# Memory stage of a decoder trunk: weights 16 to 33 loaded two units further ahead, halves of weights 32 and 33 in turn

### What is the reference?

```python
mem_k_prompt = jnp.einsum('bmd,lde->lbme', mem_prompt, w_xa_k).reshape(DEPTH, bp, N_MEM, XA_HEADS, XA_HEAD_DIM)
mem_v_prompt = jnp.einsum('bmd,lde->lbme', mem_prompt, w_xa_v).reshape(DEPTH, bp, N_MEM, XA_HEADS, XA_HEAD_DIM)
...
h = rmsnorm(x, norm_mix[l])          # then the first mixer:
proj = h @ w_in                      # 1024 x 6144, the columns of units 32, 33, ...
```

### What does the change do?

Units 16 to 31 now have four buffers as well: units with u % 4 of 2 and 3 go into x_in, which held the memory rows (transposed at the start of the kernel). The loads of units 16 to 33 wait for the low half of the unit four before instead of two before. ScalarE waits for tiles finished (mem_done) instead of the first matmul of the next tile. Both halves of units 32 and 33 are made in the loop's regular turn, after tiles 30 and 31.

```diff
-        EARLY = 16
+        EARLY = 32
         def raw_of(u):
             if u >= EARLY:
                 return w_raw[:, u % 2, :]
-            return w_raw[:, u % 4, :] if u % 4 < 2 else w_early[:, u % 4 - 2, :]
+            if u % 4 < 2:
+                return w_raw[:, u % 4, :]
+            return w_early[:, u % 4 - 2, :] if u < 16 else x_in[:, u % 4 - 2, :]
...
-            def load(src, kb):
+            def load(src, kb, back=1):
                 s, n = t.unit()
-                if not isinstance(n, int) or n > 1:
-                    sp.wait_ge(w_split[s], n - 1)
+                sp.wait_ge(w_split[s], n - back)
...
                 if u >= 4:
-                    sp.wait_ge(w_split[s], n - 2 if u < EARLY + 2 else n - 1)
+                    sp.wait_ge(w_split[s], n - 2)
...
             def pool_units(g, first):
-                columns(we, g * 256)
-                columns(we, g * 256 + P)
+                columns(we, g * 256, 2 if first else 1)
+                columns(we, g * 256 + P, 2 if first else 1)
...
                 act.wait_ge(*raw_arrived(u))
-                act.wait_ge(w_used[s], n)
+                if u == 34:
+                    act.wait_ge(w_used[s], n)
+                elif u >= 2:
+                    act.wait_ge(mem_done, u - 1)
                 copy(w_hi[:, s, :], raw_of(u), mw_hi_done)
...
-                if u < 31:
-                    w_hi_half(u + 2)
+                w_hi_half(u + 2)
...
             first_hi(KT - 1)
-            w_hi_half(33)
             memory_out(3)
             w_hi_half(34)
...
-                if u < 30:
-                    lo_of(u + 2)
+                lo_of(u + 2)
...
-                if u == 30:
-                    lo_of(32)
             natural(31)
             lo_half(1, KT - 1)
             dve.wait_ge(lo_ready, KT)
-            lo_of(33)
             lo_of(34)
```

More of the change, by code:

```diff
@@ L523, in _, with columns @@
             t = Tally()
-            def load(src, kb):
+            def load(src, kb, back=1):
                 s, n = t.unit()
-                if not isinstance(n, int) or n > 1:
-                    sp.wait_ge(w_split[s], n - 1)
+                sp.wait_ge(w_split[s], n - back)
                 sp.dma_start(w_raw[:, s].rearrange("p (k n) -> p k n", k=kb), src).then_inc(w_loaded[s], 16)
-            def columns(w, at):
-                load(w.rearrange("(k p) n -> p k n", p=P)[:, :, ds(at, P)], KT)
+            def columns(w, at, back=1):
+                load(w.rearrange("(k p) n -> p k n", p=P)[:, :, ds(at, P)], KT, back)
             def out_rows(w, chunk, kb):
```

### What did one profiled run look like?

One profiled execution on the slowest core, in us unless ns is written; L12 is line 12 of the kernel. 1 busy time (PEld: TensorE's weight loads), 2 busy tenths in 40 slices (PEclk: granted clock), 3 DMA queues, 4 the chain that ended last, 5 costly groups with the idle time before them and its releaser, 6 DMA issues.

```text
span 2294.9 us, 35274 instructions
## 1 busy us (share of the span) xinstructions
PE 2223.7 (97%) x14643; PEld 2124.8 (93%) x14643; DVE 1279.2 (56%) x1925; ACT 728.6 (32%) x1340; POOL 849.3 (37%) x437
## 2 busy tenths in 40 slices
PE   9989999999999999999999999999999999999997
PEld 9889999999999999999889889989988998999987
DVE  5654455333333337444595883686388368774456
ACT  5422011000000003322355652355255235342235
POOL 0015344344444434332213544453354444343321
PEclk9999999999999999999999999999999999999999
DMA  9531111111111113433212421332242124143332
GB/s 292 178 123 37 51 41 50 43 46 46 46 46 46 46 46 94 148 111 132 91 38 81 124 89 47 90 114 78 60 120 87 52 77 131 40 139 119 120 132 91
DMA packets 256712, 202.99 MB, mean 88 GB/s; under 512 B 7483, under 2 KB 239627, under 8 KB 255541
## 3 DMA queue, kind: packets, MB, share of 16 engines
q1 hardware_dynamic: 206302, 128.81, 19.3%
q10 hardware_dynamic: 50279, 72.35, 9.4%
HBM read 180.68 MB, written 21.14 MB: 88 GB/s over the span
## 4 chain that ended last, share of the span: by engine, by line
PE 79%; DVE 13%; ACT 4%; issue 2%; DMA 1%; ACTq 0%; DVEq 0%; POOL 0%; SPq 0%; POOLq 0%
PE acc L830 44%; PE acc L859 12%; PE acc L1153 5%; PE acc L1029 2%; PE acc L887 2%; PE acc L1300 2%; DVE bc L2572 1%; PE acc L1457 1%; PE acc L1452 1%; PE acc L1442 1%; PE acc L1267 1%; DVE xsq_sum L2278 1%; PE M L1281 1%; PE acc L1099 1%; PE acc L1205 1%
## 5 line engine op out<-in xcount | busy, mean ns | idle before, releaser
L693 POOL TENSOR_TENSOR w_hi<-w_raw,zero 128x1024 fp32r<-128x1024 f32 x147 | 292.1, 1987 | 1135.4 <-PE acc L830 791.3
L830 PE MATMUL acc<-h_hi,w_hi 128*128 128x344 f32 x2472 | 552.6, 332 | 13.4 <-DVE w_lo L2208 5.8
L830 PE MATMUL acc<-h_lo,w_hi 128*128 128x344 f32 x2472 | 526.4, 321 | 0.0
L830 PE MATMUL acc<-h_hi,w_lo 128*128 128x344 f32 x2472 | 524.0, 320 | 0.0
L830 PEld LDWEIGHTS acc<-h_hi,w_hi 128*128 128x128 f32 x2472 | 413.6, 189 | 35.6 <-issue 23.8
L830 PEld LDWEIGHTS acc<-h_lo,w_hi 128*128 128x128 f32 x2472 | 419.6, 190 | 0.0
L830 PEld LDWEIGHTS acc<-h_hi,w_lo 128*128 128x128 f32 x2472 | 414.4, 189 | 0.0
L696 POOL TENSOR_TENSOR w_lo<-w_raw,w_hi 128x1024 fp32r<-128x1024 f32 x147 | 390.3, 2655 | 11.5
L2270 DVE TENSOR_TENSOR x<-acc,x 128x1032 f32<-128x1032 f32 x144 | 177.0, 1231 | 280.1 <-PE acc L859 217.6
L2572 DVE SCALAR_TENSOR_TENSOR xb<-raw,prm,xb 128x1024 f32<-128x1024 f32 x48 | 95.9, 1999 | 111.5 <-ACT xb L1930 110.3
L1794 ACT ACTIVATE prob<-M,mx,nrstd 128x256 f32<-128x256 f32 x64 | 36.1, 565 | 172.4 <-DVE mx L2447 139.9
(11 more groups left out here) (396 smaller groups left out, 3923.8 us busy)
## 6 DMA issues: line engine op xcount, KB each, us to landing
w_raw<-in_w_in_even SPq DMA_DIRECT2D x48, 512.0 KB, 3.8
w_raw<-in_w_in_odd SPq DMA_DIRECT2D x41, 512.0 KB, 3.8
cache<-in_cache_mem_k ACTq DMA_DIRECT2D x16, 1024.0 KB, 7.8
cache<-in_cache_mem_v ACTq DMA_DIRECT2D x16, 1024.0 KB, 5.1
dec<-acs_rows ACTq DMA_DIRECT2D x32, 512.0 KB, 3.8
w_raw<-in_w_out_even SPq DMA_DIRECT2D x16, 512.0 KB, 3.6
w_raw<-in_w_xa_q SPq DMA_DIRECT2D x16, 512.0 KB, 4.0
w_raw<-in_w_xa_o SPq DMA_DIRECT2D x16, 512.0 KB, 3.3
```

What stands on the lines that cost most here:

```text
L693: pool.tensor_tensor(hi, raw_ap, zcol.to_broadcast([P, width]), ALU.add).then_inc(w_hi_done, 1)
L830: ins = pe.matmul(acc[a][:, n * 512:n * 512 + CH], wt[:, s, w], mv[:, k, n * CH:(n + 1) * CH], start=(k == 0 and j == 0), stop=(k == KT - ...
```

### What were the times without the change?

| | |
|---|---|
| median of 3 runs | 2296.94 us (2295.13 to 2298.24) |
| profiled execution | 2296.81 us, its span 2294.9 us |
| TensorE matmul (PE) busy | 2223.7 us, 97% of the span |
| VectorE (DVE) busy | 1279.2 us, 56% |
| ScalarE (ACT) busy | 728.6 us, 32% |
| GpSimd (POOL) busy | 849.3 us, 37% |
| chain that ended last | PE 79%, DVE 13%, ACT 4% |
| DMA | 88 GB/s over the span |

### What happened to the run time?

New time over old: 0.9941, so faster.

The changed kernel takes 2283.38 us (median of 4 runs, 2282.02 to 2283.76) against 2297.43 us of the kernel before (4 runs, 2295.13 to 2298.24): ratio 0.9941, 95% interval 0.9929 to 0.9953, about 14 us less. The span of the profiled execution went from 2294.9 to 2281.9 us, 13.0 us less. TensorE's busy time is 2219.6 us (97%) after 2223.7; the others are within 1 us of what they were.

The account below looks back on a forecast made before the run. TensorE was taken to bound the kernel, waiting for weights in the memory stage. Savings of 5.0 + 5.1 + 2.6 = 12.7 us, less 1 us for later waits, gave 2285.3 us, range 2281.0 to 2290.0.

Parts of the forecast that it names:

- The pace of the tiles: Memory stage, tiles 17 to 31: 3.54 us each falls to an estimated 3.15, saving about 5 us.
- The 5.3 us that the prediction read as TensorE's wait: Memory stage: TensorE stood 5.3 us for low halves, behind ScalarE's 5.0 us wait for loads issued two units ahead.
- ScalarE's dropped wait for the next tile's first product: Memory stage: dropped along with keeping four weights in flight; about 5 us saved over 14 tiles for both together.
- Unit 33's first product: Memory stage's end: weight 33's low half, made in its regular turn, is there at about 132.6 us, 5.1 us earlier.
- The half clock behind the gap: Behind the 4.59 us gap at the memory stage's end: without that gap roughly 2.6 us more come back.
- One microsecond was taken off for waits further on: After the memory stage: later waits swallow part of the shift, 1 us off the 12.7 us sum.
- The way in which it might have ended slower: Loads collide with key and value stores, added halves delay the input projection's last tiles: about 2298 us; slower 0.02.

### Why was the prediction right, point by point?

The main cause: with the weights from unit 18 on loaded four units ahead instead of two, TensorE no longer waits for weights there, and with the halves of units 32 and 33, the first two weights of the input projection, made in turn it no longer stands 4.59 us at the start of that projection; the half clock behind both gaps went with them. In the traces of before and after the 13.0 us of the span divide like this:

| stretch | before, us | after, us | difference, us | forecast, us |
|---|---|---|---|---|
| start to the read-out of tile 17 | 79.77 | 80.43 | +0.66 | 0 |
| read-out of tile 17 to that of tile 31 | 49.62 | 43.55 | -6.07 | -5 |
| to the first product of unit 33 | 8.38 | 2.64 | -5.74 | -5.1 |
| to the first pooling product | 46.57 | 44.22 | -2.35 | -2.6 |
| to the end of the span | 2110.56 | 2111.06 | +0.50 | +1 |

- The forecast was 2285.3 us, in a range of 2281.0 to 2290.0; the kernel took 2283.38. Every term of the sum went the way it was put, and the terms were off by about 1 us at most. (The sum itself is 2296.94 - 11.7 = 2285.24.)
- The pace of the tiles was estimated at 3.15 us from the spacing of tiles without a late load (3.03 to 3.31). It is 43.55 / 14 = 3.11 us. This term missed by the most, 5.0 against 6.07 us. Half of that is a slip: at 3.15 us the 14 tiles take 44.1 us, and 49.62 - 44.1 is 5.5, not 5.0. The rest is the pace.
- That the load depth sets this pace is shown: with the loads issued two units ahead again, in the same four buffers, the 14 tiles took 49.79 us and the kernel 2289.45. Of the 6.07 us, 3.60 is idle time of the matmuls (busy 46.01 of 49.62 us before, 43.54 of 43.55 after); the same 366 matmuls were also busy 2.47 us less. About 1.7 of these are the half clock: in the kernel before, it was granted at 0.83, 0.50 and 0.82 over the three windows of 2 us from 94 to 100 us, so 2 x (0.17 + 0.50 + 0.18) = 1.7 us, an estimate. The other 0.8 was not divided further. The 5.3 us that the prediction read as TensorE's wait is that of its weight loads; the matmuls stood 3.6. The first and third of these windows (length, PE, PEld, DVE, ACT, POOL busy, granted clock, DMA share, GB/s):

```profile
94.00:96.00 2.00, 1.10 (x6) 1.10 (x7) 2.00 (x3) 1.43 (x3) 0.00 (x0) 0.83 0.27 81
...
98.00:100.00 2.00, 2.00 (x16) 2.00 (x16) 1.24 (x2) 0.38 (x1) 0.00 (x0) 0.82 0.52 141
```

- The prediction named ScalarE's dropped wait for the next tile's first product beside the load depth, without dividing the gain between them. The dropped wait had no part in the pace: with the old wait alone put back the 14 tiles took 43.56 us, unchanged. When the weight is there, the high and low half are made while TensorE works on the tile between, and here that hid the later start of the chain. The wait costs 0.86 us once, at unit 33 (3.50 against 2.64 us after the last read-out); the kernel took 2284.07 us, which its runs hardly separate from 2283.38.
- Unit 33's first product was forecast at 3.2 us after the last read-out, and it came after 2.64. Of the 5.74 us gained, 1.49 lie ahead of unit 32's first product (2.12 us after the last read-out before, 0.63 after), which the prediction did not price by itself, and 4.25 between the first products of units 32 and 33. With the late places of these halves put back alone, unit 33's first product came after 8.29 us again, with a gap of 4.91, and the kernel took 2290.01 us, though its load had come early: order in the programs of ScalarE and VectorE, not the load, made this gap. By estimate about 1.1 of the 4.59 us before was a VectorE instruction that ran longer beside GpSimd (last section).
- The half clock behind the gap was put at 2.6 us and gave back 2.35. The cause was shown by keeping the late halves and putting 34 unused matmuls (4.23 us) into the gap: unit 33 came as late as with the gap empty, the clock stayed at 1.00, and the stretch behind took 44.14 us instead of 46.22. The Trainium skill, "TensorE: Matmul & The Clock Gate", section "What's actually happening", says that "activity releases the throttle"; these two runs agree, 1.00 with the filler and 0.50 without. The filler gave back 2.08 us of the traces; the medians, 2288.37 against 2290.01 us, are 1.64 apart, and their runs overlap by 0.1 us.
- One microsecond was taken off for waits further on. From the first pooling product to the end it was 2110.56 us before and 2111.06 after: the shift was carried through almost whole. TensorE was busy for 97% of the span in both; what the 0.5 us is made of stays open.
- The way in which it might have ended slower was that the loads collide with the stores of keys and values. They still meet: after the change the loads issued at 86.66 and at about 90.0 us, behind a store of 1 MB issued at 85.18, landed after 6.6 and 7.1 us. But four units ahead that is early enough: no wait of ScalarE for a load is left between 60 and 145 us. Before, its two longest waits for a load (2.74 and 1.70 us) were for loads issued less than 2 us behind such a store, which landed after 6.3 and 5.2 us, where the loads just ahead of the stores took 4.4 and 3.8. No run moved the stores, so how much of the lateness was theirs is not shown.

The start to tile 17 is 0.66 us longer in the trace of after; no run was made for that. In the four other runs, whose edits touch this part only by ScalarE's wait and by two loads, it was 79.08 to 80.22 us, so it scatters by as much.

### What carries over to other kernels?

Where a chain of load, high half, low half and matmul runs in turn, look first at what ended the wait of its first engine: if it is a transfer, issue it earlier into any buffer that has gone dead, and do not expect much from shortening waits further down the chain, which TensorE's work on the unit between can hide, as it did here. Check the seam to the next stage on its own: work placed behind the loop's last turn can leave the longest gap of the stage. Price a TensorE gap with the half clock behind it; here a gap of 4.59 us cost about 2.4 us more.

### What did the runs show of the hardware?

A VectorE subtraction of 128x1024 took 1.22 us alone and 2.17 us beside GpSimd's split of a pooling weight; the run with the late halves of unit 33 put back shows it step by step. GpSimd's pw_lo started at 127.77 us and took 2.13 us, where it took 1.27 in the kernel before; VectorE's subtraction h_lo ended within that time, at 128.78, and its next instruction, w_lo, ended at 130.99, about 1.1 us after pw_lo had ended at 129.90. That looks like turns: each instruction waits until the other engine's is done. In the kernel before, the same meeting stretched h_lo from 1.24 to 2.34 us, and it too ended about 1.1 us after pw_lo (136.46 and 135.37). It stood right ahead of unit 33's low half, so by estimate about 1.1 of the 4.59 us gap came from there:

```profile
134.10 1.27 POOL L696 TENSOR_TENSOR pw_lo<-pw_raw,pw_hi 128x512 fp32r<-128x512 f32 x1
134.12 2.34 DVE L2199 TENSOR_TENSOR h_lo<-h,h_hi 128x1032 fp32r<-128x1032 f32 x1 [0.80 <-ACT h_hi L1557]
```

After the change the meeting is still there, and h_lo takes 2.22 us, but nothing on TensorE's path waits for it. The Trainium skill, "SBUF — State Buffer", section "Who interferes with whom", says that a VectorE instruction with two SBUF inputs contends with a GpSimd instruction that reads SBUF; both are of that kind here, and the longer times above agree. No run took GpSimd's work away, so this cause is read from the timeline and not tested.

The clock also fell behind a shorter gap than the one at the seam: before the change TensorE stood 1.81 us at 93 us, and the granted clock was 0.83 from 94 to 96 us and 0.50 from 96 to 98; behind idle times of 1.24 us at 122 and at 130 us it stayed at 1.00. After the change the longest idle time left in this stage is 1.12 us, at 76 us, and the clock stays at 1.00 from 60 to 146 us.
